# Stick-breaking suffix sums in one PSUM bank, the two key blocks of a step one behind the other

**Trace summary.** One profiled execution on the slowest core, in us unless ns is written; L12 is line 12 of the kernel. 1 busy time (PEld: TensorE's weight loads), 2 busy tenths in 40 slices (PEclk: granted clock), 3 DMA queues, 4 the chain that ended last, 5 costly groups with the idle time before them and its releaser, 6 DMA issues.

```text
span 1107.4 us, 15667 instructions; the slowest of 8 cores (1100.4 to 1107.4 us)
## 1 busy us (share of the span) xinstructions
PE 1074.1 (97%) x5982; PEld 932.9 (84%) x5982; DVE 675.1 (61%) x1123; ACT 469.6 (42%) x833; POOL 61.4 (6%) x50
## 2 busy tenths in 40 slices
PE   6999999999999999999899999989999999999996
PEld 5788888888888888887688888879999889999996
DVE  6877787778777877555745886666555453331202
ACT  7754343343434345454656653454444332320001
POOL 0000000000000000000000000321212220000001
PEclk9999999999999999999999999999999999999998
DMA  9534274647555746899876710410302111999920
GB/s 272 188 86 162 82 234 142 208 134 218 163 172 162 219 128 186 259 245 281 259 234 190 191 38 1 151 65 28 112 28 95 38 46 53 318 332 330 295 93 20
DMA packets 68121, 178.63 MB, mean 161 GB/s; under 512 B 7888, under 2 KB 10448, under 8 KB 65104
## 3 DMA queue, kind: packets, MB, share of 16 engines
q1 hardware_dynamic: 68048, 177.64, 52.1%
HBM read 143.76 MB, written 33.85 MB: 160 GB/s over the span
## 4 chain that ended last, share of the span: by engine, by line
PE 92%; DMA 3%; DVE 2%; ACT 1%; POOL 1%; issue 1%; SPq 0%; DVEq 0%; POOLq 0%; ACTq 0%
PE ps L976 20%; PE ps L978 20%; PE ps L977 20%; PE ps L1161 14%; PE ps L1315 7%; PE ps L1337 4%; PE ps L1131 2%; PE ps L1189 2%; PE ps L1295 1%; DMA ring_b<-kept_b 1%; DMA x_f<-kept_a 1%; PE ps L1268 1%; DMA x_raw<-xT 1%; PE ps L1283 1%; PE ps L1304 0%
## 5 line engine op out<-in xcount | busy, mean ns | idle before, releaser
L976 PE MATMUL ps<-operands_a,op_hi 128*128 128x512 f32 x352 | 137.9, 392 | 7.2 <-DVE operands_a L2089 7.2
L977 PE MATMUL ps<-operands_a,op_hi 128*128 128x512 f32 x352 | 137.7, 391 | 0.0
L978 PE MATMUL ps<-operands_a,op_lo 128*128 128x512 f32 x352 | 137.7, 391 | 0.0
L976 PE MATMUL ps<-ring_b_r,x 128*128 128x512 f32 x260 | 102.6, 395 | 5.4 <-ACT y L1585 4.4
L978 PE MATMUL ps<-ring_b_r,x 128*128 128x512 f32 x260 | 101.7, 391 | 0.0
L977 PE MATMUL ps<-ring_b_r,x 128*128 128x512 f32 x260 | 101.7, 391 | 0.0
L1527 ACT ACTIVATE hidden<-ps 128x512 f32<-128x512 f32 x80 | 47.8, 597 | 117.5 <-PE ps L978 117.4
L976 PE MATMUL ps<-operands_b,op_hi 128*128 128x512 f32 x240 | 93.4, 389 | 0.0
L977 PE MATMUL ps<-operands_b,op_hi 128*128 128x512 f32 x240 | 93.4, 389 | 0.0
L978 PE MATMUL ps<-operands_b,op_lo 128*128 128x512 f32 x240 | 93.4, 389 | 0.0
L976 PEld LDWEIGHTS ps<-operands_a,op_hi 128*128 128x128 f32 x352 | 66.5, 189 | 20.9 <-issue 7.2
(11 more groups left out here) (295 smaller groups left out, 2189.1 us busy)
## 6 DMA issues: line engine op xcount, KB each, us to landing
ring_b<-kept_b SPq DMA_DIRECT2D x65, 256.0 KB, 4.3
down_raw<-wd SPq DMA_DIRECT2D x22, 512.0 KB, 8.7
kept_b<-sums_t SPq DMA_DIRECT2D x11, 1024.0 KB, 4.9
kept_a<-sums_s SPq DMA_DIRECT2D x11, 1024.0 KB, 7.1
x_f<-kept_a SPq DMA_DIRECT2D x44, 256.0 KB, 4.6
w<-wg SPq DMA_DIRECT2D x22, 512.0 KB, 9.9
w<-wu SPq DMA_DIRECT2D x22, 512.0 KB, 9.8
w<-wd SPq DMA_DIRECT2D x22, 512.0 KB, 4.7
```

Source lines behind the costliest of these rows:

```text
L976: pe.matmul(out, wa, xa, start=start, stop=False, skip_group_check=True)
L977: pe.matmul(out, wa, xb, start=False, stop=False, skip_group_check=True)
L978: return pe.matmul(out, wb, xa, start=False, stop=stop, skip_group_check=True)
```

**Timings so far.**

| | before |
|---|---|
| median of the runs | 1109.92 us (1109.36 to 1110.71) |
| the profiled execution | 1109.71 us, its span 1107.4 us on the slowest core |
| spans of the cores | 1100.4 to 1107.4 us |
| PE (TensorE matmul) busy | 1074.1 us, 97% |
| DVE (VectorE) busy | 675.1 us, 61% |
| ACT (ScalarE) busy | 469.6 us, 42% |
| chain that ended last | PE 92%, DMA 3%, DVE 2%, ACT 1%, POOL 1%, issue 1% |

**Task.**

```python
def stick_breaking(q, k, v, q_pos, k_pos):
    z = jnp.einsum('bqhd,bkhd->bhqk', q, k).astype(jnp.float32) * (SB_HEAD_DIM ** -0.5)
    mask = k_pos[None, :] < q_pos[:, None]
    log_stay = jnp.where(mask, jax.nn.log_sigmoid(-z), 0.0)
    between = lax.cumsum(log_stay, axis=3, reverse=True) - log_stay
    w = jnp.where(mask, jnp.exp(jax.nn.log_sigmoid(z) + between), 0.0)
    return jnp.einsum('bhqk,bkhd->bqhd', w, v.astype(jnp.float32))
```

**Change tried.** The suffix sums of both blocks use one bank. `later_suffix` (2 matmuls) now stands at the head of the tick, before the scores; VectorE subtracts the sums of the later block; behind the scores `earlier_suffix` adds the rest of the later block and the triangle of the earlier one to the same bank (4 matmuls), and VectorE subtracts again. `carry_on` adds the rest of the earlier block (2 matmuls). `arg_ready` and `s_full` count two for a step. On VectorE both subtracts, each of 264 columns, stand ahead of the taking out of the next scores. `T_ALL` is no longer used.

```diff
--- before.py
+++ after.py
@@ -371,7 +371,7 @@
         ident, tail_rows = cst[:, 0:P], cst[:, C_TAIL:C_TAIL + TAIL]
         assert where[0] <= down_end
         where[0] = down_end
-        T_ALL, T_GE, T_LT = range(3)
+        _, T_GE, T_LT = range(3)
 
 
         big = where[0]
@@ -463,7 +463,7 @@
         ps = ctx.enter_context(nc.psum_tensor("ps", [P, 8, 512], F32))
         bank_pairs = [ps[:, 2 * b:2 * b + 2, :] for b in range(4)]
         psA, psC, psD = bank_pairs[0], bank_pairs[2], bank_pairs[3]
-        Z, S = ps[:, 0:2, 0:MQ2], ps[:, 2:4, 0:MQ2]
+        Z, S = ps[:, 0:2, 0:MQ2], ps[:, 3, 0:MQ2]
         O, DT = ps[:, 4, :], ps[:, 5, :]
         DS = [ps[:, 0:2, :], ps[:, 2:4, :], ps[:, 0:2, :]]
 
@@ -1183,31 +1183,33 @@
                                   start=True, stop=True)
                 last.then_inc(z_full, 1)
 
-            def add_sums(s, which, onto, of, start=False):
+            def add_sums(s, which, of, start=False):
 
                 for part in (sph, spl):
-                    last = pe.matmul(S[:, onto, :], tri[:, which, :], part[:, s.slot, of * MQ2:(of + 1) * MQ2],
+                    last = pe.matmul(S, tri[:, which, :], part[:, s.slot, of * MQ2:(of + 1) * MQ2],
                                      start=start and part is sph, stop=False, skip_group_check=True)
                 return last
 
-            def suffix(s):
+            def later_suffix(s):
 
                 pe.wait_ge(spl_ready, s.n + 1)
                 if s.first and s.n:
-                    pe.wait_ge(arg_ready, s.n)
+                    pe.wait_ge(arg_ready, 2 * s.n)
                 elif s.n == 0:
                     pe.wait_ge(v0_added, NVADD)
-                for b in range(2):
-                    add_sums(s, T_GE, b, b, s.first)
-                add_sums(s, T_ALL, 1, 0).then_inc(s_full, 1)
+                add_sums(s, T_GE, 0, s.first).then_inc(s_full, 1)
+
+            def earlier_suffix(s):
+
+                pe.wait_ge(arg_ready, 2 * s.n + 1)
+                add_sums(s, T_LT, 0)
+                add_sums(s, T_GE, 1).then_inc(s_full, 1)
 
             def carry_on(s):
 
                 if not s.last:
-                    pe.wait_ge(arg_ready, s.n + 1)
-                    for b in range(2):
-                        add_sums(s, T_LT, b, b)
-                    add_sums(s, T_ALL, 0, 1).then_inc(carried, 1)
+                    pe.wait_ge(arg_ready, 2 * s.n + 2)
+                    add_sums(s, T_LT, 1).then_inc(carried, 1)
 
             def values(s):
 
@@ -1248,7 +1250,7 @@
                 elif r == 0:
                     pe.wait_ge(zs_ready, NSTEP)
                 else:
-                    pe.wait_ge(arg_ready, NSTEP)
+                    pe.wait_ge(arg_ready, 2 * NSTEP)
                 for c in range(2):
                     if r < 2:
                         rows = slice(HD * r, HD * r + HD)
@@ -1365,10 +1367,12 @@
                 if tick == 0:
                     for fill in FILL[0][0]:
                         project(*fill)
+                for s in staged(tick, 1):
+                    later_suffix(s)
                 for s in staged(tick, 0):
                     scores(s)
                 for s in staged(tick, 1):
-                    suffix(s)
+                    earlier_suffix(s)
                 for fill in FILL[tick][0] if tick else []:
                     project(*fill)
                 for s in staged(tick, 1):
@@ -1853,7 +1857,7 @@
                 else:
                     evac_high(finished(0, 1)[:1], True)
                 for s in staged(tick, 1):
-                    act.wait_ge(arg_ready, s.n + 1)
+                    act.wait_ge(arg_ready, 2 * s.n + 2)
                     act.activation(zs[:, s.slot, :], zs[:, s.slot, :], ACT.Exp).then_inc(wt_ready, 1)
                     act.wait_ge(wt_ready, s.n + 1)
                     if s.n >= 2:
@@ -1866,7 +1870,7 @@
                     if s.n >= 2:
 
                         if STEPS[s.n - 2].last:
-                            act.wait_ge(s_full, s.n - 1)
+                            act.wait_ge(s_full, 2 * s.n - 2)
                         else:
                             act.wait_ge(carried, CARRIES[s.n - 2] + 1)
                     act.activation(sph[:, s.slot, :], u[:, s.slot, :], ACT.Copy).then_inc(sph_ready, 1)
@@ -2575,16 +2579,17 @@
             setup_mix()
             dve.wait_ge(masks_in, 16)
             for tick in range(TICKS):
+                for s in staged(tick, 1):
+                    for b in range(2):
+                        z = zs[:, s.slot, b * MQ2:(b + 1) * MQ2]
+                        dve.wait_ge(s_full, 2 * s.n + b + 1)
+                        dve.tensor_tensor(z, z, S, ALU.subtract).then_inc(arg_ready, 1)
                 for s in staged(tick, 0):
                     scores_out(s)
                 if tick == 0:
                     evacuate(finished(0, 0))
                     for t in range(VADD0, NB):
                         value_low(0, t)
-                for s in staged(tick, 1):
-                    z = zs[:, s.slot, :].rearrange("p (x c) -> p x c", x=2)
-                    dve.wait_ge(s_full, s.n + 1)
-                    dve.tensor_tensor(z, z, S, ALU.subtract).then_inc(arg_ready, 1)
                 if tick:
                     evacuate(finished(tick - 1, 1), values_out=True, keys_out=True)
                 for s in staged(tick, 0):
```

**Estimate beforehand.** TensorE was taken to bound the kernel through the sixteen stick-breaking steps and behind them. The terms -5.8 + 1.2 + 1.4 + 0.7 = -2.5 us gave 1107.4 us, range 1105.0 to 1110.3.

**Effect.** Run time went up by 1.1%.

| | before | changed |
|---|---|---|
| median | 1110.09 us | 1121.51 us |
| ratio to before | | 1.0106 (95% interval 1.0091 to 1.0121) |
| spans of the cores | 1100.4 to 1107.4 us | 1111.1 to 1119.2 us |
| first score to first differential score | 155.1 us on all cores | 165.6 to 166.9 us |
| behind that, to the end | 243.7 to 245.0 us | 244.8 to 245.3 us |

The account below looks back on a forecast made before the run.

Parts of the forecast that it names:

- Saving of 48 matmuls at 0.12 us: Stick-breaking loop on TensorE: four of twelve sum matmuls go from each of twelve steps, 5.8 us less.
- Bubble of 0.05 to 0.1 us a step: Earlier block's sums wait for a half-width subtract (0.42 us), covered by six score matmuls (0.73 us): 1.2 us given back.
- Scores taken out about 1.2 us later: On VectorE both subtracts stand ahead of taking out the scores, which so starts about 1.2 us later in the step.
- That fits in an ordinary step: The softplus split, needed 0.73 us earlier, had ended 2.6 us before its use, so the later scores fit.
- Short early steps: Early steps without room for later scores: savings of three steps (1.4 us) lost, about 0.7 us on top.
- strongest way to the other side: VectorE late for most first subtracts, 0.5 us in each of sixteen; short steps lose 2 us more: about 1113 us; slower 0.16.

**Why the prediction was wrong.**

It said 1107.4 us (1105.0 to 1110.3), slightly faster; measured were 1121.5 us against 1110.1 us. The step that failed is the price of the new waits. The prediction took the later scores to fit in an ordinary step and set 3.3 us in all (1.2 for the wait between the sums, 2.1 for the short steps) against the 5.8 us saved; 16.4 us of new delay came in.

**The main cause.** The change put VectorE on TensorE's path in two ways, and neither had the slack that the prediction gave it. First, VectorE does both subtracts ahead of taking out the scores, so everything behind the scores (softplus, weights, their low parts) comes later in each tick, one pass of the loop. Second, the earlier block's sums on TensorE wait for VectorE's first subtract at the head of the tick, a point where VectorE can still be held up with work of the tick before. With the scores taken out between the subtracts the kernel took 1113.6 us instead of 1121.5 us; with the split of the tail queries (two small ops of VectorE) moved behind the subtracts of the last tick it took 1117.2 us. With both, the stretch from the first scores to the first differential scores (the loop) took 154.2 us, against 165.6 us in the changed kernel and 155.1 us before. The first way is the larger: about 7.7 us of the loop where TensorE's clock fell alike, against 4.5 us for the second, and of these about 1.5 us are the clock's. 0.9 us is in both, as the first move also shortens the long wait of the last tick from 3.6 to 2.7 us.

**Saving of 48 matmuls at 0.12 us, 5.8 us: right.** Exactly 48 matmuls went, and in the changed kernel the sum matmuls stand 0.12 us apart where nothing waits. The budget on core 1: take from the distance of every two starts on TensorE in the loop the median distance for that shape (0.122 us for 264 columns, 0.120 for 256, 0.227 for 512, 0.112 for 132). The excess is 4.6 us before and 21.0 us in the changed kernel. 21.0 - 4.6 - 5.9 = 10.5 us, as measured for the loop. So 16.4 us of new delay stood against the saving.

**Bubble of 0.05 to 0.1 us a step at the wait for the half subtract: right in size, where VectorE is free.** The half subtract took 0.41 to 0.43 us as estimated (0.42), and the first of the four sums behind the scores is followed 0.18 us later instead of 0.12 us. The lines of an ordinary step of the changed kernel:

```profile
727.80 0.28 PE L1189 MATMUL ps<-spl,tri 128*128 128x264 f32 x1
...
728.12 0.43 DVE L2586 TENSOR_TENSOR zs<-zs,ps 128x264 f32<-128x264 f32 x1 [2.06 <-PE ps L1189]
...
728.65 0.34 PE L1189 MATMUL ps<-sph,tri 128*128 128x264 f32 x1
728.83 0.28 PE L1189 MATMUL ps<-spl,tri 128*128 128x264 f32 x1
...
729.73 0.70 DVE L2565 COPY zs<-ps 128x528 f32<-128x528 f32 x1
```

The sums of the later block end at 728.08, the subtract runs to 728.55, just inside the cover of the six score matmuls. The last line is the taking out of the scores.

**Scores taken out about 1.2 us later: right (1.1 us, from the head of the tick). "That fits in an ordinary step": wrong.** It was judged from one use alone, the low part of the softplus for the next sums, which had 2.6 us to spare; and indeed TensorE never waited for it (core 2). Other results of the same late chain are needed within the tick: the low part of the weights, the free output bank of the unit before (three waits of 0.4 us), the projection banks (1.0 us) and weight splits of GpSimd that queue behind it (0.9 us in tick 10). Even with two banks and all 168 sum matmuls, the new order on TensorE and VectorE alone made the loop 3.9 us longer.

**Short early steps, savings lost and 0.7 us on top: the mechanism right, the size too small.** The values waited 1.8, 1.9 and 0.5 us for the weights' low part in ticks 2 to 4, where they had waited 0.4 us in one. The scores of tick 5 start 44.8 us behind the first scores instead of 41.7 us: of these 3.1 us, 0.2 us are the two sum matmuls that now stand ahead of the scores, so the short steps lost their savings and 2.9 us on top, not 0.7 us.

**The last tick: missed.** The prediction named a late first subtract as its strongest way to the other side, as 0.5 us in each of sixteen steps, and gave being slower 16%. Its own sum for it was too low: sixteen times 0.5 us and 2 us more are 10 us, which makes about 1117 us and not about 1113 us. The wait came in four steps, three of 0.4 to 0.7 us and one of 3.6 us in the last. That one could have been read from the trace of the kernel before, where the two ops of 64x4 already filled 3.60 us of VectorE just ahead of the last tick's subtract. They cost nothing there, and nothing was gained when they were moved in the kernel before (155.1 us again), because its last tick asks VectorE for nothing until the values. With GpSimd's overlapping op made one that reads nothing (it wrote zeros, and the low part of that weight was left out), the wait fell to 1.48 us.

**The clock: put at nothing.** No core lost clock in this loop before. In the changed kernel every core had a granted clock of 0.50 (1.2 GHz) for 6.8 us of the loop, which is 3.4 us short of full-speed work. What that cost depends on where it fell. In the last tick it cost nearly its size: with the scores between the subtracts, where every core had the same 2.7 us wait, the loop took 156.4 us where the clock held and 159.2 us where it fell by that much. In tick 3 a shortfall of 1.7 us cost nothing: with the tail split moved, the loop took 161.1 us on the four cores that had it and on the four that had not, since TensorE's next wait (1.4 us, for a weight split) took it up. The Trainium skill, "TensorE: Matmul & The Clock Gate", section "What's actually happening", has these two levels and ties the lower one to an idle TensorE; the trace agrees (on core 2 of the changed kernel the clock fell to 0.50 after 2.3 us of the 3.6 us wait).

What stays open: how the 16.4 us part between late scores and late first subtract exactly, as taking the scores out earlier also removes the waits for the first subtract in ticks 5 and 8, and whether the kernel with both moves is faster as a whole, since no whole run of it at full clock was measured.

**What to carry to other kernels.**

Work taken off a saturated engine is worth its issue distance only if no new wait comes in; here 5.8 us were saved in full and 16.4 us of delay came back. Before an engine is made to wait for another in the middle of a loop body, look at every pass of the loop, the last above all, for when the other engine is free at that point: VectorE's 61% busy did not show it, and the op of 64x4 that took 2.29 us instead of 0.16 us did: it was an engine being held. In an engine's order, try the instruction that heads the longest chain ahead of the others: here taking the scores out ahead of the second subtract gave back about 7.7 us.

**What the runs showed of the hardware.**

In these traces a VectorE op with both inputs in SBUF that starts during a GpSimd op that reads SBUF ends only behind it: an op of 64x4 by 0.03 us (2.29 us instead of 0.16 us), one of 128x256 by 0.28 us (1.52 instead of 0.41 us), one of 128x528 by 0.57 us (1.42 instead of 0.70 us). So did a one-input SBUF op, the clamp of u: 0.43 us as a rule, 2.21 us here.

```profile
745.57 2.35 POOL L2765 TENSOR_TENSOR wl<-raw,wh 128x1024 fp32r<-128x1024 f32 x1
746.00 2.21 DVE L2568 TENSOR_SCALAR u<-zs 128x528 f32<-128x528 f32 x1
```

Which op started first decided it: the two-input op that VectorE started at 849.92, 0.08 us ahead of GpSimd's kl op, kept its 0.69 us, and the kl op took 1.76 instead of 1.30 us. Ops that read PSUM kept their time beside GpSimd (two subtracts of 0.41 and 0.43 us within the GpSimd op of 778.92 to 781.48 us). A GpSimd op that only writes, 0.94 us long, did not hold VectorE. The Trainium skill, "SBUF — State Buffer", section "Who interferes with whom", says that VectorE and GpSimd share a pair of SBUF ports, which VectorE needs for ops in the two-port modes and, against a GpSimd op that reads SBUF, for ops with two SBUF inputs, and not for the others; the trace agrees in all four cases, though no row shows the mode of the clamp.

A wait of TensorE costs more than its idle time: behind a wait at full clock, the second matmul of 264 columns starts 0.20 to 0.23 us behind the first instead of 0.12 us, so about 0.1 us a wait. And the same wait of 2.7 us cost one core 2.8 us of clock and another nothing, in one and the same execution.
